# Indexer scores taken two heads at a time between half chunks of the first mixer, selections spread over the last three mixers

### What does this kernel compute?

```python
h = x * (1.0 + sc1) + sh1
proj = h @ w_in[l]
q, k, v, qi, ki, wi, fl = jnp.split(proj, split_at, axis=-1)
...
k_top = min(TOPK_KEYS_MAX, S // 4)                                   # 128
rel = jax.nn.relu(jnp.einsum('bthd,bsd->bths', qib, ki))             # 8 indexer heads of 64
score = jnp.einsum('bths,bth->bts', rel, wib) * (IDX_DIM ** -0.5)
score = jnp.where(key_pos[None, None, :] <= t[None, :, None], score, -jnp.inf)
_, sel = lax.top_k(score, k_top)
...
for m, o in enumerate((o_a, o_b, o_c, o_d)):
    gate = jax.nn.sigmoid(h @ w_merge_gate[l, m])
    term = gate * (o.reshape(B, S, MIX_WIDTH) @ w_branch[l, m])
    mixed = term if mixed is None else mixed + term
```

### What was edited?

TensorE takes the indexer's scores of two heads at once, in twelve pairs, one after each half chunk of the first mixer's six. ScalarE takes one relu for both heads of a pair, into `logit` and `prob` by turns; VectorE accumulates them, and its fill of `score` is gone. The first mixer is written out ahead of the loop. VectorE selects ahead of mixers 1, 2 and 3 (token tiles 3, 2, 1), over the keys of the tile rather than 512. In the last mixer GpSimd makes its first two bias tables after the low part of chunk 5 rather than after 2 and 3, and the sync engine loads two of their rows two turns later.

```diff
-        banks = [ctx.enter_context(nc.psum_tensor(f"bank{i}", [P, 512], F32)) for i in range(4)]
+        banks = [ctx.enter_context(nc.psum_tensor(f"bank{i}", [P, 512], F32)) for i in range(2)]
+        sc_both = ctx.enter_context(nc.psum_tensor("sc_both", [P, 2, 512], F32))
+        banks += [sc_both[:, 0], sc_both[:, 1]]
...
-                    if j == 5:
+                    if j == (5 if step else 7):
...
-                    if j == 6:
+                    if j == (6 if step else 8):
...
-            n = 0
-            for i in range(1, ST):
-                for h in range(IH):
-                    if n >= 2:
-                        pe.wait_ge(ix_relu, n - 1)
-                    lo = DH * (h % 2)
-                    pe.matmul(sc_ps[n % 2][:, 0:P * i + P], qiT[lo:lo + DH, h // 2, i * P:i * P + P],
-                              kiT[lo:lo + DH, 0:P * i + P], start=True, stop=True).then_inc(ix_full, 1)
-                    n += 1
-
-            def mixer(n):
+            def index_pair(m):
+
+                i, pair = m // (IH // 2) + 1, m % (IH // 2)
...
+                    pe.wait_ge(ix_relu, m)
+                w = P * i + P
+                for at in range(0, w, 256):
+                    end = min(at + 256, w)
+                    for b in range(2):
+                        lo = DH * b
+                        mm = pe.matmul(sc_ps[b][:, at:end], qiT[lo:lo + DH, pair, i * P:i * P + P],
+                                       kiT[lo:lo + DH, at:end], start=True, stop=True)
+                mm.then_inc(ix_full, 1)
+
+            def mixer(n, indexer=False):
...
-                    split_product(ps, j % RING).then_inc(pj_full, 1)
+                    if indexer:
+                        split_product(ps, j % RING, range(KC // 2))
+                        index_pair(2 * j)
+                        split_product(ps, j % RING, range(KC // 2, KC)).then_inc(pj_full, 1)
+                        index_pair(2 * j + 1)
+                    else:
+                        split_product(ps, j % RING).then_inc(pj_full, 1)
...
-            with pe.Fori(0, 3) as n:
+            mixer(0, indexer=True)
+            with pe.Fori(1, 3) as n:
                 mixer(n)
             mixer(3)
...
+            def index_relu(m):
+                w = P * (m // (IH // 2) + 1) + P
+                act.wait_ge(ix_full, m + 1)
+                if m >= 2:
+                    act.wait_ge(ix_acc, 2 * m - 2)
+                act.activation((logit, prob)[m % 2][:, :, 0:w], sc_both[:, :, 0:w], ACT.Relu).then_inc(ix_relu, 1)
+
+            def mixer(n, last=False, indexer=False):
...
                 for u in range(8):
+                    if indexer and u < 6:
+                        index_relu(2 * u)
                     act.wait_ge(pj_full, base + u + 1)
...
                     if u < 6:
                         high(at + (u + 2) // RING * RING, u + 2)
+                    if indexer and u < 6:
+                        index_relu(2 * u + 1)
...
-            dve.memset(score, MASKED).then_inc(zero_r, 1)
...
-            def topk(n):
-
-
-                dve.tensor_copy(work, score[:, bass.ds(n, 1), :].rearrange("p o n -> p (o n)")).then_inc(topk_step, 1)
...
+            def topk(i):
+
+                w = P * i + P
+                dve.wait_ge(ix_mask, i)
+                dve.tensor_copy(work[:, 0:w], score[:, i - 1, 0:w]).then_inc(topk_step, 1)
...
-            with dve.Fori(0, 3) as n:
-                topk(n)
+            mixer(0)
+            for n in range(1, MIXERS):
+                topk(ST - n)
                 mixer(n)
-            mixer(3)
...
+                behind = (5, 5, 9, 10) if indexer else (2, 3, 9, 10)
```

More of the change, by code:

```diff
@@ L35 @@
 PSTEPS = HPM // 2 * ST
+IPAIRS = IH // 2 * (ST - 1)
 GATES = 8
@@ L259, in build @@
         ix_mask = sem("ix_mask")
-        zero_r = sem("zero_r")
         mixed_zero = sem("mixed_zero")
@@ L585, in _ @@
                 split_product(take(2 + i), i).then_inc(pj_full, 1)
[L587 to L590, removed]
-            n = 0
-            for i in range(1, ST):
-                for h in range(IH):
-                    if n >= 2:
-                        pe.wait_ge(ix_relu, n - 1)
-                    lo = DH * (h % 2)
-                    pe.matmul(sc_ps[n % 2][:, 0:P * i + P], qiT[lo:lo + DH, h // 2, i * P:i * P + P],
-                              kiT[lo:lo + DH, 0:P * i + P], start=True, stop=True).then_inc(ix_full, 1)
-                    n += 1
-            def mixer(n):
+            def index_pair(m):
+                i, pair = m // (IH // 2) + 1, m % (IH // 2)
+                if m == 0:
+                    pe.wait_ge(pj_free[0], 3)
+                    pe.wait_ge(pj_free[1], 3)
+                    pe.wait_ge(ki_in, 32)
+                    pe.wait_ge(ada1_r, 1)
+                else:
[9 more added lines that the diff above has]
+            def mixer(n, indexer=False):
                 half = PJ0 // 2 + PJN // 2 * n
@@ L632, in scores @@
                     if q == 0:
-                        pe.wait_ge(ix_relu, IH * (ST - 1))
+                        pe.wait_ge(ix_relu, IPAIRS)
                     else:
@@ L960, in mixer @@
                     high(at + CHN, CHN + 1)
-            with act.Fori(0, 3) as n:
+            mixer(0, indexer=True)
+            with act.Fori(1, 3) as n:
                 mixer(n)
@@ L1111, in _ @@
             dve.tensor_scalar(fgs[:, 2, :], fgs[:, 0, :], -1.0 / SCALE, None, ALU.mult).then_inc(fg_step, 1)
-            dve.wait_ge(zero_r, 1)
             dve.wait_ge(pj_free[1], 1)
@@ L1119, in _ @@
                 for h in range(IH):
-                    dve.wait_ge(ix_relu, n + 1)
+                    part_of = (logit, prob)[n // 2 % 2][:, h % 2, 0:w]
                     wi = wi_t[:, i, h:h + 1]
+                    if h % 2 == 0:
+                        dve.wait_ge(ix_relu, n // 2 + 1)
                     if h == 0:
-                        dve.tensor_scalar(score[:, i - 1, 0:w], logit[:, n % 2, 0:w], wi, None, ALU.mult).then_inc(ix_acc, 1)
+                        dve.tensor_scalar(score[:, i - 1, 0:w], part_of, wi, None, ALU.mult).then_inc(ix_acc, 1)
                     else:
                         dve.wait_ge(ix_acc, n)
-                        dve.scalar_tensor_tensor(out=score[:, i - 1, 0:w], in0=logit[:, n % 2, 0:w], scalar=wi,
+                        dve.scalar_tensor_tensor(out=score[:, i - 1, 0:w], in0=part_of, scalar=wi,
                                                  in1=score[:, i - 1, 0:w], op0=ALU.mult, op1=ALU.add).then_inc(ix_acc, 1)
@@ L1131, in _ @@
                                   mask_t[:, 1, OFF[i] + P * i:OFF[i + 1]], ALU.add).then_inc(ix_mask, 1)
-            dve.wait_ge(ix_mask, ST - 1)
-            def topk(n):
-                dve.tensor_copy(work, score[:, bass.ds(n, 1), :].rearrange("p o n -> p (o n)")).then_inc(topk_step, 1)
[L1138 to L1142, removed]
+            def topk(i):
+                w = P * i + P
+                dve.wait_ge(ix_mask, i)
+                dve.tensor_copy(work[:, 0:w], score[:, i - 1, 0:w]).then_inc(topk_step, 1)
+                for s in range(TOPK // 8):
+                    dve.wait_ge(topk_step, 2 * s + 1)
+                    dve.max(best8[:], work[:, 0:w]).then_inc(topk_step, 1)
+                    dve.wait_ge(topk_step, 2 * s + 2)
+                    dve.match_replace(work[:, 0:w], best8[:], work[:, 0:w], TAKEN).then_inc(topk_step, 1)
                 dve.wait_ge(topk_step, TOPK // 4 + 1)
-                dve.tensor_scalar(score[:, bass.ds(n, 1), :].rearrange("p o n -> p (o n)"), work, TAKEN / 2, MASKED,
+                dve.tensor_scalar(score[:, i - 1, 0:w], work[:, 0:w], TAKEN / 2, MASKED,
                                   ALU.is_gt, ALU.mult).then_inc(topk_done, 1)
@@ L1499, in _ @@
             pool.wait_ge(masks_in, 16)
+            pool.wait_ge(forget_out, 16 * ST)
             def mixer(n, indexer):
@@ L1523, in table @@
                     ins.then_inc(bias_r, 1)
+                behind = (5, 5, 9, 10) if indexer else (2, 3, 9, 10)
                 for j in range(2, CHN if indexer else CHN + 1):
                     low(CHN * n + CH0 + j, j)
-                    if j in (2, 3, 9, 10):
-                        table((2, 3, 9, 10).index(j))
+                    for head in range(HPM):
+                        if behind[head] == j:
+                            table(head)
                 for c in range(KC):
```

### What did one profiled run look like?

One profiled execution on the slowest core, in us unless ns is written; L12 is line 12 of the kernel. 1 busy time (PEld: TensorE's weight loads), 2 busy tenths in 40 slices (PEclk: granted clock), 3 DMA queues, 4 the chain that ended last, 5 costly groups with the idle time before them and its releaser, 6 DMA issues.

```text
span 1006.6 us, 11651 instructions
## 1 busy us (share of the span) xinstructions
PE 894.7 (89%) x4015; PEld 649.5 (65%) x4015; DVE 562.0 (56%) x951; ACT 436.3 (43%) x718; POOL 325.1 (32%) x192
## 2 busy tenths in 40 slices
PE   1798999999999999999999996189999999999950
PEld 0574777787778877787776554166676676677620
DVE  4735854558454954412443456646766766666527
ACT  0324344543545254624452111456666666756411
POOL 0241435476446736484545012510000000000066
PEclk9786899999999999999999997589999999999985
DMA  8940246435552656434645716659999999999352
GB/s 349 290 127 22 72 150 232 154 104 165 179 198 83 177 162 218 130 112 151 210 139 199 258 78 216 244 207 327 384 383 385 383 378 387 388 371 375 118 184 108
DMA packets 131880, 221.40 MB, mean 220 GB/s; under 512 B 8608, under 2 KB 70388, under 8 KB 131592
## 3 DMA queue, kind: packets, MB, share of 16 engines
q1 hardware_dynamic: 124792, 195.83, 56.4%
q10 hardware_dynamic: 4752, 16.78, 4.2%
q0 software_dynamic: 2304, 8.39, 2.3%
HBM read 206.01 MB, written 23.15 MB: 228 GB/s over the span
## 4 chain that ended last, share of the span: by engine, by line
PE 67%; issue 10%; POOL 8%; DVE 7%; DMA 3%; ACT 3%; SPq 0%; POOLq 0%; DVEq 0%; ACTq 0%
PE bank L843 11%; PE bank L577 7%; PE bank L579 6%; PE bank L578 6%; PE bank L815 6%; PE bank L817 6%; PE bank L816 6%; PE bank L719 6%; PE bank L597 2%; POOL arena L1512 2%; DMA arena<-in_w_ada 2%; POOL wlo L1489 2%; PE bank L664 2%; PE bank L805 2%; POOL arena L1521 1%
## 5 line engine op out<-in xcount | busy, mean ns | idle before, releaser
L1489 POOL TENSOR_TENSOR wlo<-arena,whi 128x1024 fp32r<-128x1024 f32 x68 | 163.6, 2410 | 268.0 <-ACT whi L893 268.0
L577 PE MATMUL bank<-h_hi,whi 128*128 128x512 f32 x480 | 193.5, 403 | 5.2 <-DVE h_lo L1091 2.1
L579 PE MATMUL bank<-h_hi,wlo 128*128 128x512 f32 x480 | 188.8, 393 | 0.0
L578 PE MATMUL bank<-h_lo,whi 128*128 128x512 f32 x480 | 188.7, 393 | 0.0
L843 PE MATMUL bank<-arena,bc 128*128 128x512 f32 x256 | 114.3, 600 | 0.8 <-DVE bc L1401 0.8
L577 PEld LDWEIGHTS bank<-h_hi,whi 128*128 128x128 f32 x480 | 91.4, 190 | 27.5 <-issue 5.8
L1577 POOL DMA_INDIRECT arena<-y_slots,slot_i x8 | 7.6, 956 | 304.3 <-DMA y_slots<-soft 302.4
L579 PEld LDWEIGHTS bank<-h_hi,wlo 128*128 128x128 f32 x480 | 91.2, 190 | 19.7
L578 PEld LDWEIGHTS bank<-h_lo,whi 128*128 128x128 f32 x480 | 91.5, 191 | 17.7
L817 PE MATMUL bank<-w_lo,hs_hi 128*128 128x512 f32 x256 | 101.2, 395 | 0.0
L1174 DVE CUSTOM_DVE_ANT_0 soft<-bank,arena 128x128 f32<-128x128 f32 (+3 forms) x64 | 28.7, 486 | 121.8 <-issue 121.7
(11 more groups left out here) (187 smaller groups left out, 1497.0 us busy)
## 6 DMA issues: line engine op xcount, KB each, us to landing
arena<-in_w_exp_gate SPq DMA_DIRECT2D x16, 2048.0 KB, 10.7
arena<-in_w_exp_up SPq DMA_DIRECT2D x16, 2048.0 KB, 10.3
arena<-in_w_exp_down SPq DMA_DIRECT2D x16, 2048.0 KB, 10.2
arena<-in_w_ada SPq DMA_DIRECT2D x32, 512.0 KB, 4.8
arena<-in_w_merge_gate SPq DMA_DIRECT2D x32, 512.0 KB, 3.8
arena<-in_w_in SPq DMA_DIRECT2D x28, 512.0 KB, 4.0
arena<-row_bias SPq DMA_DIRECT2D x16, 640.0 KB, 5.3
arena<-in_w_ada SPq DMA_DIRECT2D x8, 1024.0 KB, 12.3
```

Source lines behind the costliest of these rows:

```text
L577: pe.matmul(ps[:], whi[:, slot, k, :], h_hi[:, k, :], start=(k == 0), stop=False)
L578: pe.matmul(ps[:], whi[:, slot, k, :], h_lo[:, k, :], start=False, stop=False)
L579: mm = pe.matmul(ps[:], wlo[:, slot, k, :], h_hi[:, k, :], start=False, stop=(k == KC - 1))
L1489: pool.tensor_tensor(wlo[:, slot], raw[:, slot], whi[:, slot].bitcast(F32), ALU.subtract).then_inc(lo_r, 1)
```

### What were the times without the change?

| what | value |
|---|---|
| median of 3 runs | 1008.26 us |
| the profiled execution | 1008.45 us, its span 1006.6 us |
| TensorE busy | 894.7 us (89% of the span) |
| VectorE busy | 562.0 us (56%) |
| ScalarE busy | 436.3 us (43%) |
| GpSimd busy | 325.1 us (32%) |
| mean granted clock of TensorE | 0.938 |
| L893, high part of a weight chunk (ScalarE) | 1050 ns each, x68 |
| L1489, low part of a weight chunk (GpSimd) | 2410 ns each, x68 |
| L577 to L579, matmuls of `split_product` | 403, 393, 393 ns each, x480 each |

### Faster or slower?

Run time went down by 1.2%.

The changed kernel takes 995.23 us (median of 4 runs, 991.74 to 996.59) against 1007.16 us for the kernel before beside it (median of 4, 1005.79 to 1008.35). The ratio is 0.9876, with a 95% interval of 0.9855 to 0.9897: about 12 us, or 1.2%, faster.

The account below looks back on a forecast made before the run. Where the change acts, the prediction took a round trip through ScalarE and VectorE, not an engine, as the bound. 29.6 - 9.8 - 3.0 = 16.8 us off 1008.3 gave 991.5 us, between 985.5 and 998.5.

Parts of the forecast that it names:

- VectorE's accumulation as what held the banks: In the indexer's scores, 78.0 to 105.3 us: each head waits for a bank ScalarE empties and VectorE's accumulation releases.
- The indexer's own stage and the slow chunk behind it: Ahead of the first mixer: removing the stage saves 27.3 us, plus 2.3 us of the slowly clocked chunk, 29.6 together.
- Twelve pairs cost 9.8 us: TensorE's queue in the first mixer: twelve added pairs, four each at 256, 384 and 512 keys, make 9.8 us.
- half of the 512-key length for 256 keys: Pairs at 256 keys in the first mixer: each priced at half of 1.06 us.
- No wait between pairs: First mixer's half chunks: relu and accumulation, 1.61 us at 512 keys, fit into 2.7 us; clock stays at 1.0.
- 3 us at the seam to the softmax: Before the first softmax step: the last pair's delayed relu and its accumulation hold that step up, costing 3 us.
- The moved selections and the late bias tables stay hidden: Selections behind other products, two shrunk to 256 and 384 keys, and the last mixer's later bias tables: no time added.
- The rival in the prediction: At the twelve pairs: each stalls TensorE about 2.3 us, adding 27 us, giving 1019 us; chance of slower 0.03.

### Why was the prediction right, and which of its terms were off?

The forecast was 991.5 us between 985.5 and 998.5, faster; the measured median is 995.23 us. The mechanism held, two of its terms had the wrong size in opposite directions, and some small things were not in the sum.

The main cause of the gain is that the indexer's scores no longer have a stage of their own. Before, the 24 heads took 27.3 us there at a granted clock of 0.58, and 23 waits of their weight loads and matmuls, 17.2 us in all, ended with a relu of ScalarE that emptied a bank. (The matmuls of two heads overlap, so TensorE still counts as busy for 24.88 of the 27.3 us.) The chunk behind the stage took 7.8 us instead of 5.4. Between the half chunks of the first mixer the same scores cost 13.0 us, at a clock of 1.00 and without a wait. From the copy of the fourth indexer chunk to the third softmax step the two traces take 76.64 and 60.47 us: 16.2 us, the whole gain and more. With the pairs put back into a stage of their own, all else kept, the kernel took 1011.6 us, 0.46% over the kernel before: there a pair of 512 keys took 2.08 us of matmuls, at a clock of 0.57 over the stage, and 1.12 us of waiting. With the place kept and one head at a time instead of a pair it took 1005.7 us, and with only the selections moved 1008.1 us: the gain needs the place and the pairing together, and the move of the selections has no part in it. How the 27.3 us divide between the low clock and the waits is not shown.

The pace of the old stage can be read from ScalarE's relus in the kernel before, at 512 keys:

```profile
99.01 0.60 ACT L914 ACTIVATE soft<-bank 128x512 f32<-128x512 f32 x1 [1.32 <-PE bank L597]
99.85 0.60 ACT L914 ACTIVATE soft<-bank 128x512 f32<-128x512 f32 x1 [0.24 <-PE bank L597]
101.76 0.60 ACT L914 ACTIVATE soft<-bank 128x512 f32<-128x512 f32 x1 [1.32 <-PE bank L597]
```

Two heads came every 2.75 us, and each relu waited for TensorE's matmuls. The prediction also named VectorE's accumulation as what held the banks; at this point of the trace it held nothing, as the relus did not wait for it.

Point by point:

- *The indexer's own stage and the slow chunk behind it, 29.6 us, removed, all on the path.* Right, and a little more. The time from the copy of the last indexer chunk to that of the first mixer's first chunk was 35.6 us, one chunk of 5.44 and 30.2 more.
- *Twelve pairs cost 9.8 us, by the length of the mixers' score matmuls.* This is the step that failed, 3.2 us too little. They cost 0.87, 1.10 and 1.29 us at 256, 384 and 512 keys, four of each, 13.0 us. Taking half of the 512-key length for 256 keys was wrong by 0.34 us a pair, and the time to change over was left out: 0.09 us before a pair and 0.11 us behind it. With one head at a time between quarter chunks, 24 visits, each head cost 0.85, 1.06 and 1.28 us. Both series rise by about 0.21 us for 128 keys, and leave about 0.43 us that every visit pays, whether one head or two are in it. In the Trainium skill, the page TensorEngine Tiling (Array Packing) says under Key Properties that changing the tiling mode drains TensorE; the 0.09 and 0.11 us around a pair, whose matmuls use half of the rows each, agree in kind.
- *No wait between pairs, since relu and accumulation fit into half a chunk of 2.7 us, and the clock at 1.0.* Right in what came of it: 47.25 us busy of 47.70 at a clock of 1.00. But the accumulations of a pair did not always fit: two at 512 keys took 1.54 us at 118.99 us and 2.83 us at 123.36, as below.
- *3 us at the seam to the softmax.* Too much. Between the sixth chunk's copy and the third softmax step the new kernel takes 2.3 us longer, and 1.3 of that is the last pair; the seam itself costs 1.0 us, since half a chunk of gate products stands ready to cover VectorE's last accumulation. The errors nearly cancel, by luck and not by the reasoning: 0.6 us more removed, 3.2 us more for the pairs, 2.0 us less at the seam, so 16.8 us forecast and 16.2 measured there.
- *The moved selections and the late bias tables stay hidden.* Nearly. Moved alone they made the kernel 0.15% slower (1.0006 to 1.0025). In the last mixer the late bias tables hold up the low part of chunk 6, and TensorE waits 0.53 us for it at its first gate product (0.35 us at that place before, for another cause), and 0.53 us instead of 0.19 for the first transposed piece of its softmax; that mixer took 0.5 us longer in every kernel with the late tables. In the chain of waits the 15.9 us that lay between the tables and the first softmax step before are down to 1.9 us.
- *Not in the sum: the clock elsewhere.* The granted clock fell to its lower level for a few us at two branch products, 1.7 and 1.9 us lost. In a second trace of the same kernel the first drop was absent. With these, the 0.5 us above and 0.1 us elsewhere, 4.2 us were given back; 1.0 us at the start and 0.5 us at the end came on top of the 16.2, so the two traces differ by 13.5 us.
- *Not in the sum: the time outside the span.* From the first to the last instruction the two executions differ by 13.5 us, in device time by 11.9. The changed kernel's time exceeds its span by 2.4 to 3.9 us, that of the kernel before by 1.8 to 1.9. The cause stays open.

The rival in the prediction was that each pair stalls TensorE by the 2.3 us that a head cost, which would have given 1019 us. That price was misread: 27.3 us for 24 heads are 1.14 us a head, and 2.3 us for two. Between the products no pair waited for a relu. In a stage of their own the pairs did wait, 1.12 us each at 512 keys, and that kernel took 1011.6 us.

The last accumulations at the seam, VectorE's timeline of the kernel after:

```profile
118.99 1.54 DVE L1142 SCALAR_TENSOR_TENSOR arena<-soft,wi_t,arena 128x512 f32<-128x512 f32 x2 [0.78 <-ACT soft L927]
...
123.36 2.83 DVE L1142 SCALAR_TENSOR_TENSOR arena<-soft,wi_t,arena 128x512 f32<-128x512 f32 x2 [2.82 <-ACT soft L927]
126.22 0.29 DVE L1146 TENSOR_TENSOR arena<-arena,mask_t 128x128 f32<-128x128 f32 x1
126.44 0.29 DVE L1190 CUSTOM_DVE_ANT_0 soft<-sc_both,arena 128x128 f32<-128x128 f32 x1
```

The first softmax step (L1190) starts as soon as the mask is added, with no idle time ahead of it; the kernel before had 8.49 us there. VectorE became the last to arrive, but by little. Part of that little is GpSimd's: the last two accumulations took 2.83 us, the two before them 1.54, and beside the last two GpSimd made the low part of a weight chunk:

```profile
122.48 2.37 POOL L1505 TENSOR_TENSOR wlo<-arena,whi 128x1024 fp32r<-128x1024 f32 x1 [5.61 <-ACT whi L907]
```

And the cost of a visit on TensorE's timeline, same kernel:

```profile
108.42 0.39 PE L581 MATMUL bank<-h_hi,wlo 128*128 128x512 f32 x1
108.74 1.13 PE L604 MATMUL sc_both<-kiT,bc 64*128 64x256 f32 x8
109.80 0.50 PE L579 MATMUL bank<-h_hi,whi 128*128 128x512 f32 x1
110.14 0.40 PE L580 MATMUL bank<-h_lo,whi 128*128 128x512 f32 x1
```

Products follow each other every 0.23 us, so the pair could have begun at 108.65 and began at 108.74; from its start to the next product pass 1.06 us, and the product behind it takes 0.34 us to its successor instead of 0.23.

### What carries over to other kernels?

A chain of small matmuls with a round trip through two other engines belongs between large products that do not need it: here it lost its waits, and the granted clock stayed up for the products behind it. Price such a guest by the spacing of its host, the length of a chunk with it less the length of one without, and not by the guest's own matmuls; in this kernel that is 0.2 to 0.3 us more a visit, so few large visits beat many small ones. Before moving a small filler such as the column sums, look at what wait of another engine it covers: moved 2.6 us earlier they cost almost 1.6 us in each of four places.

### What did the runs show of the hardware that was not expected?

- Two heads of 64 rows each, in the two halves of the array, took the time of one: 1.29 us a pair and 1.28 us a head at 512 keys, 0.87 and 0.85 us at 256.
- The granted clock can fall with TensorE never idle: behind the column sums of the last mixer the matmuls took 0.63 us apiece instead of 0.39 for 3 to 4 us, in windows that are 100% busy. What TensorE did just before was sparse: 16 matmuls of 64 output rows in 1.09 us and 16 matmuls of one column in 1.95 us. In the trace of the kernel before, the same instructions at the same four places let it stay at 1.00, so they are not enough by themselves, and what sets the drop is open. The Trainium skill, page TensorE: Matmul & The Clock Gate, section Why this matters for your kernels, warns of idle gaps between bursts of matmuls; with the pairs in a stage of their own, where the gaps were 1.12 us at 512 keys, the clock was at 0.57, while these drops come without any gap.
- The kernel before has spans of 1002.6 to 1006.5 us over 19 executions, the changed one 988.0 to 993.3 over 8, in two groups 5 us apart. Which stretch differs between the two groups no trace shows.
- VectorE's weighted accumulations were slow whenever GpSimd worked beside them. In the changed kernel's trace each of the eight that ran beside a tensor instruction of GpSimd took 2.0 to 3.2 us, and the others at most 0.75; at 512 keys it was 2.04 us against 0.75. Each slow one ended 0.3 to 0.55 us after the GpSimd instruction, and the second trace shows the same eight. In the stage of the kernel before, GpSimd worked beside the first weighting alone: that one took 2.16 us, and the other 23 at most 0.75.
